# Decay rows of a gated delta rule, made once and loaded for each head, in a one-core encoder block

## The chip, the core and the metric

The kernel runs on one core of a Trainium2 chip. TensorE (PE) multiplies matrices from SBUF into PSUM; VectorE (DVE), ScalarE (ACT) and GpSimd (POOL) do element-wise work; SyncE (SP) issues most of the DMA transfers between DRAM and SBUF. The engines run side by side and meet only at semaphores. The metric is the time of one execution on the device in microseconds (us), as a median of several runs.

## The reference

One encoder block on 512 tokens of width 2048, in float32. After a layer norm, a joint input projection feeds two kinds of heads: eight heads of a gated delta rule with 128 channels for keys and values, and sixteen heads of sliding-window attention. One output projection joins them; a second layer norm, a mixture of 32 experts with top-2 routing, and a third layer norm follow. The part that matters here is the delta rule's decay:

```
gc = cumsum(g)                                  # over the tokens of a chunk, one row for each head
decay = exp(where(tril, gc[:, None] - gc[None, :], -inf))
L     = strict_tril(kb k^T) * decay
attn  = (q k^T) * decay
q_dec = q * exp(gc)
```

The decay matrix of a chunk needs the cumulated decay twice: as a column (a value for each row of the matrix) and as a row (a value for each column). The kernel takes chunks of 128 tokens, four for each head.

## The kernel before

Every projection of the first half is done strip by strip. A strip is 128 output columns of the input weight, 1 MB. SP loads it into one of two `raw` buffers (`strip_loads`, L602 to 606), ScalarE makes the rounded part `whi`, GpSimd the rest `wlo` (`lo`, L769), and TensorE does 16 k steps of three matmuls each (`k_steps`, L2031). Four strips belong to a head: q, k, v and the gate. SP loads a strip as soon as GpSimd is done with the one that had its buffer before.

The eight heads of the delta rule are worked in a software pipeline. While TensorE does the delta rule of head n (`gdn`, L2126), it is fed k steps of the next head's strips between the small products (`feed`), 64 k steps a round, so that each wait for another engine has matmuls to cover it. The round of head n goes: 12 k steps; transposes of L, A and v; 14 k steps; six levels of a block inverse with 3 k steps after each; two corner products of the inverse; a scan over the four chunks; then `keys(n + 1)` (L2100), the output norm and `queries(n + 1)` (L2114), which prepare the next head. After the last head TensorE goes on to the strips of the attention heads, the attention, the output projection, the router, and then the experts, whose weights stream through a ring of SBUF buffers.

The cumulated decay is made once for all heads ahead of the first round: TensorE multiplies a triangle of ones with the decays g of all 4 chunks and 8 heads (L2082; L2083 gives the totals), VectorE copies the result into the columns `tokpar` (L1375 to L1385). What each head then needs as a row is made for each head:

- `decay_columns(n)` (L1427, VectorE) spreads the head's four columns over a 128 x 512 tile `gb`.
- `keys(n)` (L2106 to 2109, TensorE) transposes the four 128 x 128 pieces of `gb` into the PSUM bank B2, between the transposes of k and the products k k^T, and signals `gc_row`.
- `decay_steps(n)` (L1430, VectorE) subtracts the column from the rows in B2, one instruction for each chunk, into the tile `dm`.
- `ahead(n)` (L945, ScalarE) makes exp(-dm), which GpSimd then masks, and the exponential of the rows in B2 for q (L955).
- In `gdn(n)` TensorE waits for both readers of B2 (`exp_row`, `diff`; L2129, L2130) before it writes the transposes of L there.

`gb` has the same SBUF address as the tiles `x64` and `zt64` of the block inverse. VectorE's order within a round (`iteration`, L1534) is: v, the output of the head before, the gate, the levels of the inverse with the next head's convolution taps between them, the corner of the inverse (L1500), `decay_columns`, the scan, k and q of the next head, `decay_steps`, the last two taps for v, the norms, and L and A of the next head. `keys(1)` and `queries(1)` stand alone after the strips of the first head, without a round to cover them.

Of the kernel before, what the change touches and what calls it, by code (L numbers as in the profile page):

```python
# [24 lines left out]
ACT = mybir.ActivationFunctionType  # L25
# [102 lines left out]
def build(nc, x, ln0_g, ln0_b, w_in, conv_w, a_log, dt_bias, gdn_norm_w, sinks, w_o, ln1_g, ln1_b,  # L128
# [11 lines left out]
    with ctx:  # L140
        def sem(name):
            return ctx.enter_context(nc.semaphore(name))

        def dram(name, shape, dt):
            return nc.dram_tensor(name, shape, dt).ap()

        h_scr = dram("h_scr", (S, D), F32)
        h1_scr = dram("h1_scr", (S, D), F32)
        slot_rows = dram("slot_rows", (E * CAP, 2), I32)
        h_scr_v = h_scr.rearrange("(t p) d -> p t d", p=P)  # L150
# [10 lines left out]
        def at(name, offset, shape, dt=F32):  # L161
            size = 4 * int(np.prod(shape[1:]))
            assert offset + size <= ARENA, (name, offset + size)
            placed[name] = offset + size
            return nc.alloc_sbuf_tensor_at(name, list(shape), dt, offset=base + offset)
# [34 lines left out]
        zt64 = at("zt64", ATT + 2 * KB * names.index("X") + KB, [P, TT, H])  # L200
        a64 = [at(f"a64_{i}", ATT + 2 * KB * names.index("A") + KB * i, [P, TT, H]) for i in range(2)]
        vn = at("vn", o, [P, P]); o += 512
        rr = at("rr", o, [P, P]); o += 512
        st = at("st", o, [P, P]); o += 512
        assert o <= CN, o

# [172 lines left out]
        taps = sem("taps")  # L379
        tanh_done = sem("tanh_done")  # L380
        silu = [sem(f"silu{j}") for j in range(4)]
        gb_ready = sem("gb_ready")
        kss_done = sem("kss_done")
        kn_step = sem("kn_step")
        kn_root = sem("kn_root")
        q_sq = sem("q_sq"); o_sum = sem("o_sum")
        gc_row = sem("gc_row"); exp_row = sem("exp_row"); diff = sem("diff"); dec_exp = sem("dec_exp"); dec = sem("dec")
        qd_done = sem("qd_done")
        gram_qk = sem("gram_qk"); LA_done = sem("LA_done")
        tr_ps = sem("tr_ps")  # L390
# [160 lines left out]
        def par(n, i):  # L551
            return tokpar[:, n - 1, i, :]
# [29 lines left out]
        def _(sp):  # L582
# [19 lines left out]
            def strip_loads(it, cols, js=range(4)):  # L602
                for j in js:
                    W(sp, strip_lo, 4 * it + j)
                    sp.dma_start(raw[slot(j)][:, :].rearrange("p (k n) -> p k n", k=KD),
                                 cols(j)).then_inc(raw_loaded[slot(j)], 16)


            def head_cols(it):
                return lambda j: w_in_v[:, :, bass.ds(it * P + j * HEADS * DK, P)]  # L610

            for t in range(TT):
                sp.wait_ge(ln_norm, t + 1)
                sp.dma_start(h_scr_v[:, t, :], xt[t][:, :]).then_inc(h_stored, 16)
            sp.wait_ge(strip_lo, 1)
            sp.dma_start(raw[slot(2)][:, :].rearrange("p (k n) -> p k n", k=KD), head_cols(0)(2)).then_inc(raw_loaded[slot(2)], 16)
            strip_loads(0, head_cols(0), js=[3])
            for it in range(1, HEADS):
                strip_loads(it, head_cols(it))
            strip_loads(HEADS, lambda j: w_in_v[:, :, C_BK + P * j:C_BK + P * (j + 1)])  # L620

            sp.wait_ge(silu[2], HEADS)
            sp.wait_ge(silu[3], HEADS)
# [248 lines left out]
        def _(act):  # L872
# [72 lines left out]
            def ahead(n):  # L945

                act.wait_ge(tr_ps, nth(n, 4, 0))
                W(act, kn_step, KN * (n - 1))
                for c in range(TT):
                    i = act.activation(T["LT"][:, c * P:(c + 1) * P], BS[:, c * P:(c + 1) * P], ACT.Square,  # L950
                                       accum_out=kn[:, K_SS, c:c + 1])
                i.then_inc(kss_done, 1)
                act.wait_ge(diff, 4 * n)
                act.activation(T["Ed"][:, :], T["dm"][:, :], ACT.Exp, scale=-1.0).then_inc(dec_exp, 1)
                act.activation(T["qd"][:, :], B2[:, :], ACT.Exp).then_inc(exp_row, 1)  # L955

            def key_root(n):
                act.wait_ge(kss_done, n)
# [325 lines left out]
        def _(dve):  # L1284
# [66 lines left out]
            def link(i):  # L1351
                n[0] += 1
                i.then_inc(bd_done, 1)
                dve.wait_ge(bd_done, n[0])
# [17 lines left out]
            dve.wait_ge(small_T, 4)  # L1372
            gcv = B0[:, 128:128 + TT * HEADS].rearrange("p (c n) -> p c n", c=TT)
            glv = B0[:, 256:256 + TT * HEADS].rearrange("p (c n) -> p c n", c=TT)
            link(dve.tensor_copy(w_(2), gcv))  # L1375
            link(dve.tensor_copy(w_(5), glv))
            link(dve.tensor_tensor(w_(4), w_(5), w_(2), ALU.subtract))
# [38 lines left out]
            def over(v):  # L1416

                return v.rearrange("p (c o) -> p c o", o=1).broadcast_to([P, TT, P])
# [5 lines left out]
            def mask(l, rows=slice(0, P)):  # L1424
                return wide(K_MASK + l * H, rows)

            def decay_columns(n):  # L1427
                dve.tensor_copy(gb[:, :, :], over(par(n, 2))).then_inc(gb_ready, 1)

            def decay_steps(n):  # L1430
                dve.wait_ge(gc_row, n)
                for c in range(TT):
                    dve.tensor_scalar(tiles("dm")[:, c, :], B2[:, c * P:(c + 1) * P], par(n, 2)[:, c:c + 1], 0.0,
                                      ALU.subtract, ALU.max).then_inc(diff, 1)

            def norms(n):
# [12 lines left out]
            def gdn1(n):  # L1449
                dve.wait_ge(dec, nth(n, 2, 0))  # L1450
                dve.wait_ge(gram_qk, nth(n, 2, 0))
                for c in range(TT):
                    i = dve.scalar_tensor_tensor(out=tiles("L")[:, c, :], in0=B0[:, c * P:(c + 1) * P],
                                                 scalar=kn[:, K_L, c:c + 1], in1=tiles("LT")[:, c, :],
                                                 op0=ALU.mult, op1=ALU.mult)
                i.then_inc(LA_done, 1)
                dve.wait_ge(gram_qk, 2 * n)
                dve.wait_ge(gc_row, n)
                dve.wait_ge(dec, 2 * n)
                dve.tensor_tensor(T["A"][:, :], B1[:, :], T["Ed"][:, :], ALU.mult).then_inc(LA_done, 1)  # L1460
                dve.wait_ge(LA_done, nth(n, 2, 0))
                for h in range(2):
                    i = dve.tensor_tensor(x64[HALVES[h], :, :], diag("L", h), mask(0, HALVES[h]), ALU.mult)
                i.then_inc(x_init, 1)
                dve.wait_ge(x_init, nth(n, 2, 0))
                dve.tensor_tensor(x64[:, :, :], wide(K_ID64), x64[:, :, :], ALU.subtract).then_inc(x_init, 1)
# [67 lines left out]
            def iteration(it, gdn=True, last=False):  # L1534
                if gdn:
                    act_silu(2, it)
                    if it > 1:
                        finish(it - 1)
                    act_silu(3, it)
                    values(it)  # L1540
                if not last:
                    conv(it, 0)
                for l in range(1, LEVELS):
                    if gdn:
                        level(l, it)
                    if not last and l > 3:
                        conv(it, 1, [l - 4])
                if gdn:
                    inverse_blocks(it)
                if not last:  # L1550
                    conv(it, 1, [2])
                if gdn:
                    corner_product(it)
                if not last:
                    conv(it, 1, [3])
                if gdn:
                    inverse_corner(it)
                if not last:
                    decay_columns(it + 1)

                def between(c):
                    if c < TT - 1 and not last:
                        conv(it, 2, [c - 1])

                if gdn:
                    scan(it, between)
                if not last:
                    act_silu(1, it + 1)
                if gdn:
                    output_squares(it)  # L1570
                if not last:
                    W(dve, o_sum, it)
                    act_silu(0, it + 1)
                    decay_steps(it + 1)
                    conv(it, 2, range(2 if gdn else 0, CONV))
                    norms(it + 1)
                    gdn1(it + 1)
# [436 lines left out]
        def _(pe):  # L2014
# [65 lines left out]
            pe.wait_ge(bd_done, BD_G)  # L2080
            g_all = wk[:, 1, :, :].rearrange("p c h -> p (c h)")
            mm(B0[:, 128:128 + TT * HEADS], tri, g_all, start=True, stop=True)  # L2082
            mm(B0[:, 256:256 + TT * HEADS], ones, g_all, start=True, stop=True).then_inc(small_T, 1)  # L2083

            def ch(name, c):
                return T[name][:, c * P:(c + 1) * P]
# [13 lines left out]
            def keys(n):  # L2100

                pe.wait_ge(silu[1], n)
                for c in range(TT):
                    i = pe.transpose(BS[:, c * P:(c + 1) * P], ch("k", c), ident)
                i.then_inc(tr_ps, 1)
                pe.wait_ge(gb_ready, n)  # L2106
                for c in range(TT):
                    i = pe.transpose(B2[:, c * P:(c + 1) * P], gb[:, c, :], ident)
                i.then_inc(gc_row, 1)
                for c in range(TT):  # L2110
                    i = mm(B0[:, c * P:(c + 1) * P], ch("k", c), ch("k", c), start=True, stop=True)
                i.then_inc(gram_qk, 1)
# [13 lines left out]
            def gdn(n, feed):  # L2126

                feed(12)
                pe.wait_ge(exp_row, n)  # L2129
                pe.wait_ge(diff, 4 * n)  # L2130
                pe.wait_ge(LA_done, nth(n, 2, 0))
                for c in range(TT):
                    i = pe.transpose(B2[:, c * P:(c + 1) * P], ch("L", c), ident)
# [481 lines left out]
```

## Time and profile before

| | before |
|---|---|
| median of 3 runs | 1912.63 us (1912.18 to 1913.05) |
| profiled execution, its own time | 1911.75 us |
| its span, first to last instruction | 1910.2 us |
| TensorE busy | 95% |
| VectorE busy | 53% |
| ScalarE busy | 33% |
| GpSimd busy | 20% |
| mean rate from and to DRAM | 263 GB/s |
| mean granted TensorE clock | 0.988 of full |

The profile's page cuts the span into 40 slices of 47.8 us, with the busy share of each engine in tenths. The timeline lists instructions by start and duration; matmuls overlap, so the distance from one group's start to the next is what a group costs in issue, and its duration is longer. An entry in square brackets is the time for which the engine had stood idle before, and what ended it.

### The profile page before, as it was taken

What the parts mean: (1) busy time and instruction counts of PE and PEld (TensorE: products, weight loads), DVE (VectorE), ACT (ScalarE), POOL (GpSimd) and SP (SyncE); (2) the same over time, 40 slices, a digit from 0 to 9 for tenths busy, and PEclk for the clock granted to TensorE, in tenths of its full rate; (3) what the DMA queues carried; (4) which work ended last, traced back from release to release, by engine and by line L of the source; (5) the groups of instructions that cost most, each with busy time, mean ns of one, the idle gap of its engine ahead of it and who ended that gap; (6) DMA issues with size and microseconds to landing.
All of it is one profiled execution on the core that took longest, in us unless ns stands there. A gap on an engine that the chain in (4) does not pass through costs nothing.

```text
span 1910.2 us, 24406 instructions
## 1 busy us (share of the span) xinstructions
PE 1810.4 (95%) x10038; PEld 1092.1 (57%) x10038; DVE 1012.4 (53%) x1666; ACT 635.7 (33%) x1052; POOL 377.5 (20%) x302
## 2 busy tenths in 40 slices
PE   6999999999999997999899999999999999999997
PEld 4778888888887776888633333333333333333332
DVE  7456655666543545433845454454545445454457
ACT  5323332343234555112323323223232322323234
POOL 0344333343334322554100000000000000000001
PEclk9999999999999998999899999999999999999998
DMA  8223222322223113525889999999999999999997
GB/s 277 76 67 85 57 59 68 88 67 67 67 75 88 45 67 132 182 97 202 317 345 427 426 427 427 426 428 426 428 427 426 428 426 426 428 425 427 426 426 332
DMA packets 147264, 503.30 MB, mean 263 GB/s; under 512 B 16680, under 2 KB 107048, under 8 KB 117840
## 3 DMA queue, kind: packets, MB, share of 16 engines
q1 hardware_dynamic: 142208, 492.67, 65.5%
q0 software_dynamic: 4944, 9.05, 1.3%
q8 instruction: 81, 1.33, 0.3%
q14 instruction: 31, 0.25, 0.0%
HBM read 496.84 MB, written 13.76 MB: 267 GB/s over the span
## 4 chain that ended last, share of the span: by engine, by line
PE 69%; DMA 21%; DVE 7%; ACT 2%; issue 1%; SPq 0%; POOLq 0%; DVEq 0%; POOL 0%; ACTq 0%
DMA ring<-in_w_up 21%; PE bank L2443 17%; PE bank L2019 11%; PE bank L2021 10%; PE bank L2020 10%; PE bank L2452 4%; PE bank L2416 4%; PE bank L2156 2%; PE bank L2161 1%; DVE att L1606 1%; DVE sc L1601 1%; DVE sc L1621 1%; PE bank L2472 1%; ACT sc L1073 1%; PE bank L2260 1%
## 5 line engine op out<-in xcount | busy, mean ns | idle before, releaser
L2443 PE MATMUL bank<-ring,xbT 128*64 128x512 f32 x2048 | 470.2, 602 | 36.1 <-DMA ring<-in_w_up 30.8
L774 POOL TENSOR_TENSOR wlo<-raw,whi 128x512 fp32r<-128x512 f32 x232 | 316.0, 1393 | 489.0 <-ACT whi L906 355.9
L1853 DVE TENSOR_TENSOR r<-r,bank 128x512 f32<-128x512 f32 x464 | 287.5, 682 | 179.8 <-PE bank L2416 179.8
L2443 PEld LDWEIGHTS bank<-ring,xbT 128*64 128x64 f32 x2048 | 145.8, 137 | 312.9 <-issue 311.1
L2019 PE MATMUL bank<-hTh,wlo 128*128 128x512 f32 x704 | 295.2, 419 | 0.1
L2021 PE MATMUL bank<-hTh,whi 128*128 128x512 f32 x704 | 276.2, 392 | 0.0
L2020 PE MATMUL bank<-hTl,whi 128*128 128x512 f32 x704 | 276.2, 392 | 0.0
L2452 PE MATMUL bank<-ring,hidT 128*64 128x512 f32 x976 | 216.3, 595 | 0.5 <-ACT hidT L1198 0.5
L822 POOL DMA_INDIRECT xb<-h_scr,idx_tok x32 | 33.8, 1055 | 837.9 <-PE bank L2428 828.5
L1858 DVE TENSOR_TENSOR yhl<-yw,yhl 64x512 fp32r<-64x512 f32 x120 | 82.7, 689 | 207.8 <-ACT yhl L1220 205.0
L906 ACT ACTIVATE whi<-raw 128x2048 fp32r<-128x2048 f32 x50 | 95.7, 1913 | 195.2 <-PE bank L2021 195.2
L1218 ACT ACTIVATE yw<-bank,wts_all 64x512 f32<-64x512 f32 x120 | 81.8, 681 | 233.5 <-PE bank L2452 231.2
L2019 PEld LDWEIGHTS bank<-hTh,wlo 128*128 128x128 f32 x704 | 133.0, 189 | 28.6 <-issue 3.3
L2021 PEld LDWEIGHTS bank<-hTh,whi 128*128 128x128 f32 x704 | 132.6, 188 | 28.8
L2020 PEld LDWEIGHTS bank<-hTl,whi 128*128 128x128 f32 x704 | 133.3, 189 | 21.0 <-issue 0.2
L2416 PE MATMUL bank<-yhl,place 128*128 128x512 f32 x480 | 144.2, 422 | 0.0
L2452 PEld LDWEIGHTS bank<-ring,hidT 128*64 128x64 f32 x976 | 67.3, 137 | 133.0 <-issue 132.4
L1196 ACT ACTIVATE hid<-bank 64x512 f32<-64x512 f32 x32 | 18.9, 590 | 368.4 <-PE bank L2443 368.4
L2416 PEld LDWEIGHTS bank<-yhl,place 128*128 128x128 f32 x480 | 80.8, 188 | 86.1 <-issue 73.0
L2019 PE MATMUL bank<-whi,mxl 128*128 128x512 f32 x256 | 99.7, 390 | 0.7 <-ACT mixT L1085 0.7
L2020 PE MATMUL bank<-wlo,mxh 128*128 128x512 f32 x256 | 99.6, 389 | 0.0
L2021 PE MATMUL bank<-whi,mxh 128*128 128x512 f32 x256 | 99.6, 389 | 0.0
(365 smaller groups left out, 1996.6 us busy)
## 6 DMA issues: line engine op xcount, KB each, us to landing
ring<-in_w_down SPq DMA_DIRECT2D x61, 2048.0 KB, 24.5
ring<-in_w_gate SPq DMA_DIRECT2D x59, 2048.0 KB, 25.5
ring<-in_w_up SPq DMA_DIRECT2D x59, 2048.0 KB, 21.5
raw<-in_w_in SPq DMA_DIRECT2D x44, 1024.0 KB, 5.6
raw<-in_w_o SPq DMA_DIRECT2D x16, 1024.0 KB, 5.1
ring<-in_w_gate SPq DMA_DIRECT2D x10, 1024.0 KB, 10.7
ring<-in_w_up SPq DMA_DIRECT2D x10, 1024.0 KB, 9.9
xt<-in_x SPq DMA_DIRECT2D x4, 1024.0 KB, 8.9
```

The costliest lines, as they stand in the source:

```text
L774: i = pool.tensor_tensor(wlo[sl][:, part, :], raw[sl][:, :].rearrange("p (k n) -> p k n", k=KD)[:, part, :], whi[sl][:, part, :].bitcast(F ...
L906: act.activation(whi[sl][:, :, :].rearrange("p k n -> p (k n)"), raw[sl][:, :], ACT.Copy).then_inc(strip_hi, 1)
L1218: act.activation(yw[lo_, q, :], rows, ACT.Copy, scale=wts_all[lo_, ORD[t]:ORD[t] + 1])
L1853: dve.tensor_tensor(v, v, comb_bank(q, tt)[:, :], ALU.add).then_inc(comb_done, 1)
L1858: dve.tensor_tensor(yhl[SLOTS:P, q, :], yw[SLOTS:P, q, :], yhl[SLOTS:P, q, :].bitcast(F32), ALU.subtract).then_inc(yw_split, 1)
L2019: mm(bank, lo_, rh, start=first, stop=False)
L2020: mm(bank, hi_, rl, start=False, stop=False)
L2021: return mm(bank, hi_, rh, start=False, stop=final)
L2156: i = mm(B1[r, c * H:(c + 1) * H], lhs, a, start=not l and not c, stop=True, skip_group_check=True)
L2416: mm(comb_bank(q, tt)[:, :], place[n % 2][:, tt * P:(tt + 1) * P], yhl[:, q, :], start=True, stop=True).then_inc(comb_ps, 1)
L2443: i = mm(GU[SLOTS * h:SLOTS * (h + 1), :], xT_[:, k, :], w[:, at_ * F:(at_ + 1) * F], start=k == 0, stop=k == KD - 1)
L2452: i = mm(DN[j][SLOTS * h:SLOTS * (h + 1), :], hidT[:, c, :], w[:, n0:n0 + F], start=c == 0, stop=c == KF - 1)
```

## The change

The triangle product is done a second time with its operands exchanged. The result has the cumulated decays as rows, one for each chunk and head: 32 rows of 128. VectorE copies them to SBUF (`g_rows`, at the address of the scan's tile `rr`), SP stores them to a DRAM tensor `g_scr`, and for each head SP loads the head's four rows onto all 128 partitions of `gb`. `decay_columns`, the four transposes a head and TensorE's waits for B2's readers are gone; VectorE's differences and ScalarE's exponential read `gb` in SBUF. SP's load for head n waits for the end of head n - 1's block inverse, whose tiles share `gb`'s address, and stands between the second and third strip load of a head.

```diff
+        g_scr = dram("g_scr", (TT, HEADS, P), F32)
...
+        g_rows = at("g_rows", o, [TT * HEADS, P]); o += 512
...
+            def decay_rows(n):
+                W(sp, zt_done, (LEVELS + 1) * (n - 1))
+                sp.dma_start(gb[:, :, :], g_scr[:, n - 1, :].partition_broadcast(P)).then_inc(g_loaded, 16)
...
-            for it in range(1, HEADS):
-                strip_loads(it, head_cols(it))
-            strip_loads(HEADS, lambda j: w_in_v[:, :, C_BK + P * j:C_BK + P * (j + 1)])
+            strip_loads(1, head_cols(1), js=[0])
+            sp.wait_ge(g_copied, 1)
+            sp.dma_start(g_scr.rearrange("c h p -> (c h) p"), g_rows[:, :]).then_inc(g_stored, 16)
+            sp.wait_ge(g_stored, 16)
+            decay_rows(1)
+            strip_loads(1, head_cols(1), js=[1, 2, 3])
+            for it in range(2, HEADS):
+                strip_loads(it, head_cols(it), js=[0, 1])
+                decay_rows(it)
+                strip_loads(it, head_cols(it), js=[2, 3])
...
+            strip_loads(HEADS, kv_cols, js=[0, 1])
+            decay_rows(HEADS)
+            strip_loads(HEADS, kv_cols, js=[2, 3])
...
-                act.activation(T["qd"][:, :], B2[:, :], ACT.Exp).then_inc(exp_row, 1)
+                act.activation(T["qd"][:, :], gb[:, :, :].rearrange("p c i -> p (c i)"), ACT.Exp).then_inc(exp_row, 1)
...
             dve.wait_ge(small_T, 4)
...
+            dve.tensor_copy(g_rows[:, :], B0[0:TT * HEADS, 384:384 + P]).then_inc(g_copied, 1)
...
-            def decay_columns(n):
-                dve.tensor_copy(gb[:, :, :], over(par(n, 2))).then_inc(gb_ready, 1)
-
             def decay_steps(n):
-                dve.wait_ge(gc_row, n)
+                dve.wait_ge(g_loaded, 16 * n)
                 for c in range(TT):
-                    dve.tensor_scalar(tiles("dm")[:, c, :], B2[:, c * P:(c + 1) * P], par(n, 2)[:, c:c + 1], 0.0,
+                    dve.tensor_scalar(tiles("dm")[:, c, :], gb[:, c, :], par(n, 2)[:, c:c + 1], 0.0,
                                       ALU.subtract, ALU.max).then_inc(diff, 1)
...
-                if not last:
-                    decay_columns(it + 1)
...
-            mm(B0[:, 256:256 + TT * HEADS], ones, g_all, start=True, stop=True).then_inc(small_T, 1)
+            mm(B0[:, 256:256 + TT * HEADS], ones, g_all, start=True, stop=True)
+            mm(B0[0:TT * HEADS, 384:384 + P], g_all, tri, start=True, stop=True).then_inc(small_T, 1)
...
-                pe.wait_ge(gb_ready, n)
-                for c in range(TT):
-                    i = pe.transpose(B2[:, c * P:(c + 1) * P], gb[:, c, :], ident)
-                i.then_inc(gc_row, 1)
...
-                pe.wait_ge(exp_row, n)
-                pe.wait_ge(diff, 4 * n)
```

## Rows read from the trace of the kernel before

**Rows 1.** The page's 40 slices: TensorE and the DMA engines, busy tenths.
```profile
PE   6999999999999997999899999999999999999997
...
DMA  8223222322223113525889999999999999999997
```
**Rows 2.** Table by stretches: stretch, length, busy us (instructions) of each engine, clock, DMA.
```profile
149.71:521.11 371.40, 371.40 (x2835) 303.43 (x2834) 231.67 (x385) 122.78 (x206) 143.48 (x108) 1.00 0.26 69
```
**Rows 3.** Waits of SP's queue, 860 to 1000 us: total, times, longest.
```profile
SPq L677 <- PE bank L2021: 17.3, 4, 8.9
```
**Rows 4.** Timeline of TensorE, key preparation of head 2: start, us, what.
```profile
148.46 0.60 PE L2108 MATMUL bank<-cst,gb 128*128 128x128 f32 x4
148.90 1.06 PE L2111 MATMUL bank<-gd_k 128*128 128x128 f32 x8
149.71 0.47 PE L2019 MATMUL bank<-hTh,wlo 128*128 128x512 f32 x1
```
**Rows 5.** Groups by line: busy us, mean ns of one, idle before.
```profile
L2108 PE MATMUL bank<-cst,gb 128*128 128x128 f32 x32 | 4.8, 273 | 0.0
```
**Rows 6.** Timeline of TensorE at the start of head 1.
```profile
86.12 0.63 PE L2104 MATMUL bank<-cst,gd_k 128*128 128x128 f32 x4 [2.10 <-DVE gd_k L1407]
...
100.73 0.66 PE L2143 MATMUL bank<-cst,gd_v 128*128 128x128 f32 x4 [1.04 <-DVE gd_v L1407]
```
**Rows 7.** Timeline of VectorE at the start of head 1.
```profile
73.13 0.19 DVE L1375 COPY wk<-bank 128x32 f32<-128x32 f32 x1 [11.68 <-PE bank L2083]
...
85.29 0.69 DVE L1407 SCALAR_TENSOR_TENSOR gd_k<-th,half 128x512 f32<-128x512 f32 x1 [0.36 <-ACT th L943]
85.89 0.69 DVE L1407 SCALAR_TENSOR_TENSOR gd_q<-th,half 128x512 f32<-128x512 f32 x1
87.23 1.13 DVE L1433 TENSOR_SCALAR gd_dm<-bank,tokpar 128x128 f32<-128x128 f32 x4 [0.65 <-PE bank L2108]
...
98.92 1.75 DVE L1407 SCALAR_TENSOR_TENSOR gd_v<-th,half 128x512 f32<-128x512 f32 x1
```
**Rows 8.** Table by stretches behind TensorE's first wait; the clock stands third from the end.
```profile
87.00:91.00 4.00, 4.00 (x21) 3.91 (x20) 3.67 (x8) 0.00 (x0) 0.00 (x0) 0.57 0.33 82
```
**Rows 9.** Timelines of SP's queue, VectorE and TensorE around head 3's preparation.
```profile
83.28 0.37 SPq L605 DMA_DIRECT2D raw<-in_w_in  x1
...
196.42 0.42 DVE L1502 TENSOR_SCALAR gd_XT<-bank 64x256 f32<-64x256 f32 x1 [1.66 <-PE bank L2174]
...
207.64 1.79 DVE L1407 SCALAR_TENSOR_TENSOR gd_k<-th,half 128x512 f32<-128x512 f32 x1
...
208.90 0.37 SPq L605 DMA_DIRECT2D raw<-in_w_in  x1
...
209.93 0.60 PE L2104 MATMUL bank<-cst,gd_k 128*128 128x128 f32 x4
...
211.40 1.12 DVE L1433 TENSOR_SCALAR gd_dm<-bank,tokpar 128x128 f32<-128x128 f32 x4
...
219.25 1.78 DVE L1407 SCALAR_TENSOR_TENSOR gd_v<-th,half 128x512 f32<-128x512 f32 x1
...
224.57 0.60 PE L2143 MATMUL bank<-cst,gd_v 128*128 128x128 f32 x4
```
**Rows 10.** DMA issues: target, queue, KB each, median us to landing.
```profile
g<-in_ln_g SPq DMA_DIRECT2D x2, 1024.0 KB, 11.2
...
dist<-in_att_consts SPq DMA_DIRECT2D x1, 384.0 KB, 4.8
...
cwraw<-in_conv_w SPq DMA_DIRECT2D x1, 48.0 KB, 2.1
```
**Rows 11.** Instructions of single lines: duration ns min/median/max, first and last start.
```profile
L1394 DVE TENSOR_SCALAR half<-xp,cw x24: 476/1128/1511, 75.2 to 510.7; 128x512 f32<-128x512 f32 x24
L1433 DVE TENSOR_SCALAR gd_dm<-bank,tokpar x32: 340/341/351, 87.2 to 521.7; 128x128 f32<-128x128 f32 x32
L1514 DVE COPY st<-bank x8: 292/292/292, 137.9 to 571.2; 128x128 f32<-128x128 f32 x8
```

More of the change, by code:

```diff
@@ L202, in build @@
         vn = at("vn", o, [P, P]); o += 512
-        rr = at("rr", o, [P, P]); o += 512
+        rr = at("rr", o, [P, P])
+        g_rows = at("g_rows", o, [TT * HEADS, P]); o += 512
         st = at("st", o, [P, P]); o += 512
@@ L381, in build @@
         silu = [sem(f"silu{j}") for j in range(4)]
-        gb_ready = sem("gb_ready")
+        g_copied = sem("g_copied"); g_stored = sem("g_stored"); g_loaded = sem("g_loaded")
         kss_done = sem("kss_done")
@@ L386, in build @@
         q_sq = sem("q_sq"); o_sum = sem("o_sum")
-        gc_row = sem("gc_row"); exp_row = sem("exp_row"); diff = sem("diff"); dec_exp = sem("dec_exp"); dec = sem("dec")
+        exp_row = sem("exp_row"); diff = sem("diff"); dec_exp = sem("dec_exp"); dec = sem("dec")
         qd_done = sem("qd_done")
@@ L617, in _, with kv_cols @@
             strip_loads(0, head_cols(0), js=[3])
-            for it in range(1, HEADS):
-                strip_loads(it, head_cols(it))
-            strip_loads(HEADS, lambda j: w_in_v[:, :, C_BK + P * j:C_BK + P * (j + 1)])
+            strip_loads(1, head_cols(1), js=[0])
[8 more added lines that the diff above has]
+                strip_loads(it, head_cols(it), js=[2, 3])
+            def kv_cols(j):
+                return w_in_v[:, :, C_BK + P * j:C_BK + P * (j + 1)]
+            strip_loads(HEADS, kv_cols, js=[0, 1])
+            decay_rows(HEADS)
+            strip_loads(HEADS, kv_cols, js=[2, 3])
             sp.wait_ge(silu[2], HEADS)
@@ L1457, in gdn1 @@
                 dve.wait_ge(gram_qk, 2 * n)
-                dve.wait_ge(gc_row, n)
                 dve.wait_ge(dec, 2 * n)
```

## The prediction

> **What bounds the kernel now.** I read the page's slices first. TensorE (PE) is at nine tenths or more almost throughout, the DMA engines only from slice 20 on [rows 1]: two halves, a projection and attention half that TensorE paces, and an expert half that the weight stream paces. The change lies in the first. The table by stretches then shows the six rounds of heads 2 to 7, from one key preparation to the next: 371.40 us, of which PE is busy for 371.40, 61.90 us a round [rows 2]. So a stall there is not to be won: a round gets shorter only by what TensorE no longer has to issue. The list of SP's waits then shows what starts the second half: the first weight loads (L677) wait for the last output-projection matmuls (L2021) [rows 3]. What TensorE saves in the first half therefore moves the start of the stream, and with it the end. All later steps wait for events, none for a clock time, so I let the saving pass one to one.
>
> **Part 1, the transposes.** In the round shown the four decay transposes start at 148.46 us and the key products behind them at 148.90: the four cost 0.44 us of issue [rows 4]. The 273 ns that the group view gives for one of the 32 is its latency, most of it under its neighbours [rows 5]; I take the distance of the starts. Heads 2 to 8 make 7 x 0.44 = 3.08 us. The three waits that leave TensorE with it (copy made, exponential made, differences made) ended no idle time in rounds where PE is never idle, and count nothing.
>
> What is late next if TensorE comes 0.44 us earlier to what follows? The norm product needs VectorE's sum and the query products need the new q; in the head of [rows 9] q is started before the decay differences that begin at 211.40, so both are ready when the next 12 feed steps begin. The nearest cover is ahead of the transposes: the key tile is ready at 207.64 + 1.79 = 209.43 and is used at 209.93, 0.5 us of slack [rows 9]. It is not made smaller, since VectorE loses work and gains none there. If it were gone, it would cost up to those 0.5 us a round.
>
> **Part 2, the start of head 1,** the one place where TensorE waits on the chain that is edited. Added on TensorE is one product with 128 columns: four such products take 149.71 - 148.90 = 0.81 us [rows 4], so 0.20. Added on VectorE is one copy of 32 x 128 from PSUM: between the 0.19 us of a 128 x 32 copy [rows 7] and the 0.29 us of a 128 x 128 copy [rows 11]; I take 0.21, since neighbours overlap by some 0.08 us. From there VectorE, ScalarE and GpSimd form one chain without slack: it ends in the k tile at 85.29, for which TensorE waits 2.10 us [rows 6, 7]. So the restart moves from 86.12 to 86.53. The column copy that is dropped ahead of the k tile gives nothing here, because k waits for ScalarE's tanh (0.36 us idle). Behind the restart 0.44 us of transposes are gone: TensorE's further work moves by 0.41 - 0.44, in effect zero.
>
> The next wait is for v: TensorE stood 1.04 us before the value transposes at 100.73, released by the tile that VectorE began at 98.92 [rows 6, 7]. That chain runs through the decay differences. Before, they began at 87.23, having waited 0.65 us for the transposes; now they begin when q is done, 85.89 + 0.69 + 0.41 = 86.99, so 0.24 us earlier. They also read SBUF instead of PSUM. No row shows that form at 128 columns. From PSUM it takes 341 ns; the same operation on 512 columns in SBUF takes 476 ns undisturbed [rows 11], four times the columns for 1.4 times the time. Bounds: as dear as 476 ns, four of them lose 0.54 us; at half the present cost they gain 0.55 us (start distances of (1.13 - 0.34) / 3 = 0.26 us [rows 7] cut to 0.13). Between these I stay with the row nearest in operation and place, scaled down: some 280 ns, a gain of 0.25 us. Everything behind it on VectorE up to v is a chain without a hole, so v comes 0.24 + 0.25 = 0.49 us earlier, and TensorE's wait shrinks from 1.04 to 0.55. Bounds of this head: from 0.3 us lost (dear reads, 0.54 - 0.24) to 1.07 us won (wait gone).
>
> The Trainium skill has a rule on this read ("VectorE: DVE Perf Modes", Why PSUM operands drop a tier, and the cycle table of the section on the TRN2 errata): a one-source fp32 operation may run two elements a cycle from SBUF, one from PSUM, with a smaller fixed part in SBUF. Worked out from its table, an estimate, that is 127 ns against 258 ns, 0.52 us for the four, and the sum below would be 0.27 us larger. The row's 341 ns for the PSUM form is already above the table.
>
> **Part 3, the clock in head 1.** After the wait of 2.10 us the granted clock fell to half for some 3.4 us (a mean of 0.57 of full between 87 and 91, so a loss of 0.43 x 4 = 1.7 us) [rows 8]. That is 1.2 instead of 2.4 GHz. With a wait of 2.3 us I expect the same stretch; if it vanishes 1.7 us are won, if it comes twice 1.7 us are lost. Both stay as ends.
>
> **Part 4, the loads.** Store and load of the rows: a small transfer landed after 2.1 us, one of 384 KB after 4.8 [rows 10]; the load of 256 KB lies between, taken 3.5. For head 1 the copy is done near 73.6; the store lands by 76, the load by 80, used at 87.0: 7 us of cover. For later heads the load waits for the corner of the inverse on the head before, done at 196.42 + 0.42 = 196.84; landed by 200.4, it is used at 211.40 [rows 9]: 11 us of cover. On SP's queue only the next strip load stands behind it. That one was issued at 208.90, held by GpSimd [rows 9], so the new wait, over at 196.84, delays nothing; in head 1 the store's round trip is over by 76 and the next strip load was issued at 83.28. Cost zero. The column copy that leaves VectorE in the later heads gives zero too: a load in its place only has to be there by 211.40. ScalarE's exponential now reads SBUF; VectorE uses it well after the differences, and TensorE's wait for v has 3.5 us of cover (below).
>
> [...]
>
> **Sum.** 3.08 + 0.49 + 0.00 = 3.6 us. The profiled execution took 1911.75 us (span 1910.2 and 1.55 around it) and becomes 1908.2. The median of the runs, 1912.63, lies 0.88 above it; applied there: 1909.0.
>
> **Rivals.** *The weight stream hides it* (time 1912.6, chance 0.11). For: from slice 20 on the DMA engines are full [rows 1], and the last 900 us can't be compressed. Against: their first load waits for TensorE [rows 3]; it would take a part of the stream that starts on its own.
> *Each transpose counts at its duration* (1903.5; chance 0.06): 32 x 0.273 = 8.7 us, plus the 0.49. Against are the distances of [rows 4].
> *The broadcast lands late* (slower; chance 0.07). Place: VectorE's wait for the load ahead of the decay differences, with the convolution's last taps, the norms and all of head n's preparation queued behind it; TensorE waits for these after its 12 feed steps. It decides once the load takes longer than 211.40 - 196.84 = 14.6 us and the cover behind it is used up: v is ready at 219.25 + 1.78 = 221.03 and used at 224.57, 3.5 us later [rows 9]; together 18.1 us. A broadcast of 1024 KB landed after 11.2 us in the full stream [rows 10]; this is a quarter of it in a thin one, so it speaks against. A load of 19 us would lose 7 x 0.9 = 6.3 us against before, less the 0.5 of head 1: 1918.4; one of 25 us would lose 48, a time near 1960.
> *The forecast*, 1909.0: chance 0.76; its own range is 1906.8 (v wait gone and the half-clock stretch gone: 3.08 + 1.07 + 1.7 = 5.85) to 1911.5 (dear reads and a second stretch: 3.08 - 0.3 - 1.7 = 1.08).
>
> **How the numbers follow.** The range of 1906.8 to 1911.7 holds nearly all of the forecast's 0.76 and, of the stream's 0.11, the part in which some of the saving survives. About 0.2% is what a measurement of this kernel can tell from no change: 3.83 us, so faster means below 1908.8. The forecast lies just short of that bound; from the bounds of head 1 and the clock I give 0.42 of it to the far side: 0.76 x 0.42 = 0.32, and with the long transposes 0.06 faster is 0.38. Same is 0.76 x 0.58 + 0.11 = 0.55. Slower is 0.07.
>
> **What would show it.** Rounds of 61.46 us with PE never idle show part 1 right; 61.90 or more show it wrong. The wait before the k transposes of head 1 should be some 2.3 us, that before v 0.5 us; four differences should take 0.8 us instead of 1.1. VectorE must show no wait ahead of the differences, and SP's strip loads should keep their places to the rounds. The first weight load should come 3.6 us earlier and so should the end. Idle TensorE ahead of the L transposes, or a first weight load earlier without an earlier end, would make the prediction wrong.

## The result, and the profile after

| | before | after |
|---|---|---|
| median | 1912.41 us (1910.73 to 1915.18, 6 runs) | 1902.22 us (1901.02 to 1905.52, 6 runs) |
| profiled execution, its own time | 1911.75 us | 1902.13 us |
| its span | 1910.2 us | 1900.6 us |

The ratio is 0.9943 (95% interval 0.9932 to 0.9953): the change saves 10.2 us where 3.6 were forecast, and the time lies below the range. A second set of five runs of the changed kernel gave 1901.3 us, 0.9941 (0.9928 to 0.9954).

The page of after, its busy times and the two slice rows that answer to [rows 1], looks like that of before:

```profile
PE 1804.1 (95%) x10008; PEld 1088.8 (57%) x10008; DVE 1006.5 (53%) x1659; ACT 635.6 (33%) x1052; POOL 375.0 (20%) x302
...
PE   6999999999999997999999999899999999999997
...
DMA  8323222332223123535899999999999999999998
```

The part of the kernel that was changed did what the forecast said. The stretch from the key preparation of head 2 to that of head 8 (it answers to [rows 2]; stretch, length, busy time and instructions of PE, PEld, DVE, ACT, POOL, clock, DMA) is 368.96 us, 61.49 a round, with TensorE still never idle:

```profile
147.19:516.15 368.96, 368.96 (x2810) 300.92 (x2808) 227.89 (x378) 122.93 (x205) 143.40 (x108) 1.00 0.28 74
```

So where are the other 6 us? I cut both executions at four points that both have: the key preparation of head 8, a branch in TensorE's program ahead of the experts, the first matmul of expert 2, and the end. All times in us; the third column is another execution of the changed kernel.

| stretch | before | after | after, again |
|---|---|---|---|
| start to the keys of head 8 | 519.43 | 516.15 | 516.1 |
| from there to the branch | 426.88 | 428.04 | 426.46 |
| branch to expert 2 | 32.12 | 25.37 | 25.26 |
| expert 2 to the end | 931.75 | 930.99 | 931.07 |

The first line is the change as forecast (-3.3). The third, -6.8, lies 430 us behind the last edited instruction. There TensorE's timeline shows, first in before, then in after (start, us, instruction; in brackets the idle time ahead of it and what ended it):

```profile
945.53 1.87 PE L2428 MATMUL bank<-cst,xb 128*128 128x128 f32 x8
952.57 9.93 PE L2443 MATMUL bank<-ring,xbT 128*64 128x512 f32 x34 [5.16 <-issue]
```

```profile
943.83 1.39 PE L2437 MATMUL bank<-cst,xb 128*128 128x128 f32 x8
945.66 10.55 PE L2452 MATMUL bank<-ring,xbT 128*64 128x512 f32 x47 [0.44 <-DVE xbT L1883]
```

Before, TensorE stood 5.16 us ahead of the first expert matmul. The releaser is "issue": no semaphore ended that wait. In after there are 0.44 us, and they end with the tile that the matmul reads. What follows the wait differs too. The first 8 us of expert matmuls, of before and of after (columns as above):

```profile
952.57:960.57 8.00, 8.00 (x26) 2.68 (x28) 4.37 (x2) 0.00 (x0) 0.00 (x0) 0.69 0.19 44
```

```profile
945.66:953.66 8.00, 8.00 (x37) 3.06 (x39) 8.00 (x5) 0.00 (x0) 0.99 (x1) 1.00 0.90 329
```

After the idle 5 us TensorE begins the experts at a mean granted clock of 0.69 (part of it at 1.2 instead of 2.4 GHz), with 26 matmuls in 8 us instead of 37. From the branch to the first expert matmul before takes 4.8 us more (6.26 and 1.47), and its first expert, begun at the lower clock, takes 2.0 us more (25.86 and 23.90); together these are the 6.8 us.

### The profile page after: what moved, and what is told of

Its sections match the earlier page's. It is cut to its first block, busy times and chain, and to the rows that moved or that the text cites. A ratio compares the mean times of both kernels' runs of the same rounds, so it can differ in the third digit from the quotient of the medians.

```text
span 1900.6 us, 24340 instructions
## 1 busy us (share of the span) xinstructions
PE 1804.1 (95%) x10008; PEld 1088.8 (57%) x10008; DVE 1006.5 (53%) x1659; ACT 635.6 (33%) x1052; POOL 375.0 (20%) x302
## 4 chain that ended last, share of the span: by engine, by line
PE 69%; DMA 22%; DVE 7%; ACT 2%; issue 1%; SPq 0%; POOLq 0%; POOL 0%; DVEq 0%; ACTq 0%
DMA ring<-in_w_up 21%; PE bank L2452 17%; PE bank L2033 11%; PE bank L2035 10%; PE bank L2034 10%; PE bank L2461 4%; PE bank L2425 4%; PE bank L2165 2%; PE bank L2170 1%; DVE sc L1615 1%; DVE att L1620 1%; DVE sc L1635 1%; PE bank L2257 1%; PE bank L2481 1%; ACT sc L1092 1%; PE bank L2269 1%
```

## Experiments: the code behind a branch

TensorE's program has, ahead of the experts, a block for the case that an expert has more tokens than slots (`with pe.If(most > SLOTS)`, L2583 of before). Here it isn't taken: TensorE branches over it to the first expert. The trace's records show the branch at 946.31 us of the span in before, and that it lasts 6.10 us there; in after it lasts 0.38 us. The DMA table of 945.5 to 949.9 us holds no transfer of instructions, and that of the stretch behind it, up to 951.5 us, holds one, of 16 KB; both tables of before, packets, MB and share of the 16 engines for each queue:

```profile
q1 hardware_dynamic: 223, 1.70, 92.8%
q0 software_dynamic: 73, 0.13, 7.5%
```

```profile
q1 hardware_dynamic: 41, 0.21, 32.8%
q0 software_dynamic: 68, 0.07, 12.9%
q8 instruction: 1, 0.02, 3.8%
```

The packet begins 3.71 us after the start of the branch, when the weight loads on q1 that fill the DMA engines have nearly drained; 2.55 us later the first expert matmul starts.

*Theory 1*: TensorE waits for the code behind the branch. How much of it is loaded already depends on where it lies in the program, and the change took 68 instructions out ahead of it (20,514 on record instead of 20,582; most are the 32 transposes, a weight load and a product each). *Theory 1a*: the fetch is late because it queues behind weight loads; *1b*: it isn't, the place alone counts. *Rival 2*: the change itself saves 10 us, by timing or clock. The tests shift TensorE's code with idle instructions, waits for the first load of x (it is there some 6 us into the span), at the head of its program, and touch nothing else (two such waits make one instruction, hence the factor 2).

**after_pad68.** The changed kernel, its code back in the place that it had before:

```diff
         def _(pe):
             mm = pe.matmul
+            for _ in range(2 * 68):
+                pe.wait_ge(ld_x[0], 16)
```

> The kernel after, with 68 semaphore waits more at the head of TensorE's program, on a semaphore that is long satisfied, under the first 15.8 us in which TensorE waits for its data. TensorE issues 68 instructions less in the kernel after than in the kernel before, so its expert code stands here where it stood before. Theory 1, code place: the wait of some 5 us that no engine ends comes back ahead of the first expert matmul, with a half-clock stretch behind it; time 1902.2 + 5 + 2 = about 1909, the projection rounds unchanged at 61.5. Theory 2, the rest of the gain comes from the timing of the weight transfers, which the 3.3 us of the first half shifted: place of code does not matter, time 1902.

Measured: 1908.37 us, 0.9987 (0.9977 to 0.9997). The wait is back at 5.49 us, in TensorE's timeline of this kernel:

```profile
949.32 13.05 PE L2454 MATMUL bank<-ring,xbT 128*64 128x512 f32 x50 [5.49 <-issue]
```

With the code in its old place the whole change is worth some 4 us (0.6 to 4.4 by the ratio's interval). Theory 1 holds and rival 2 falls.

**before_pad100.** The kernel before with 100 such instructions, so that its experts' code moves instead.

> The kernel before with 100 such idle waits at the head of TensorE's program; nothing else is changed. Theory 1, code place: the 5 us wait ahead of the first expert matmul is gone, 1912.4 - 7 = about 1905.5, rounds still 61.9. Theory 2, timing of transfers: 1912.4, wait unchanged.

Measured: 1905.50 us, 0.9965 (0.9951 to 0.9979), although its first matmul starts 1 us later than before. Its timeline shows that nothing but the operand is waited for:

```profile
947.39 13.95 PE L2445 MATMUL bank<-ring,xbT 128*64 128x512 f32 x64 [0.39 <-DVE xbT L1869]
```

Idle instructions alone make the kernel before 6.8 us faster (1912.3 to 1905.5). In the records its fetch begins 5.64 us ahead of the branch. Against this kernel, also free of the wait, the change's 1902.2 us are 3.3 less.

**after_dead.** The changed kernel with 100 idle instructions and, in every key preparation, four transposes of a constant that nobody reads:

```diff
+                for c in range(TT):
+                    pe.transpose(B2[:, c * P:(c + 1) * P], ident, ident)
```

> The kernel after with four transposes of a constant put back in each key preparation (their result is not read) and 100 idle waits at the head, so that the expert code does not stand where it stood in the kernel before. Theory 1: only the issue comes back, 7 x 0.41 to 0.44 = 3 us, time 1905; rounds 61.9; no 5 us wait. Theory 3, the transposes cost more than their issue (all of the 10 us are theirs): 1911 or 1912.

Measured: 1905.37 us, 0.9964 (0.9952 to 0.9977), no wait at the experts, and rounds of 371.56 / 6 = 61.93 us:

```profile
146.98:518.54 371.56, 371.56 (x2833) 303.43 (x2832) 228.15 (x378) 122.99 (x205) 143.50 (x108) 1.00 0.28 73
```

That is before_pad100 again: without the transposes' absence nothing of the change is left. The rows from DRAM win little by themselves.

**after_pad20, after_pad40, after_pad120.** The changed kernel with 20, 40 and 120 idle instructions.

> The kernel after with 20 idle waits at the head of TensorE's program. Theory 1: by the places at which the instruction queue of the trace fetched code, the first expert instruction stands some 27 instructions ahead of the end of a block in the kernel after; 20 more leave it in the same block, so 1902, no wait. Theory 4, any shift of TensorE's program or later start of it costs the time: 1907 or more.

> The kernel after with 40 idle waits at the head of TensorE's program. With 20 it issued 12 expert matmuls, each with its weight load, before it waited 2.2 us; theory 1 has 4 instructions left here, so 2 matmuls, then a wait of 4 to 5 us; time 1907 to 1908.

> The kernel after with 120 idle waits at the head of TensorE's program. The places with a wait so far lie at 20 to 68 more than the kernel after; the ones without at 0 and at 164 to 168. If the places with a wait are a short stretch (as long as the jump over the unused code is over one block) this one has no wait and 1902; if the stretch reaches past 120, a wait of 5 us and 1908.

Measured: 1905.05 us (0.9963, 0.9949 to 0.9977); 1908.18 (0.9974, 0.9964 to 0.9985); 1905.34 (0.9948, 0.993 to 0.9966). The first was a miss that taught most. With 20 the wait comes in the midst of the first expert, after 12 matmuls; with 40 after 2, as the timelines of the two show:

```profile
945.22 2.80 PE L2454 MATMUL bank<-ring,xbT 128*64 128x512 f32 x12
950.22 6.23 PE L2454 MATMUL bank<-ring,xbT 128*64 128x512 f32 x28 [2.20 <-issue]
```

```profile
944.01 1.07 PE L2454 MATMUL bank<-ring,xbT 128*64 128x512 f32 x2
948.89 7.40 PE L2454 MATMUL bank<-ring,xbT 128*64 128x512 f32 x22 [3.81 <-issue]
```

20 instructions more are 10 matmuls fewer, a weight load and a product each: the loaded code ends at a fixed place, and the pad moves the experts towards it. Extrapolated, the unpadded kernel has 22 matmuls before that place. At 0.22 us each (47 in 10.55 us in after) the 10 that it has more than after_pad20 last 2.2 us, which is just the wait of after_pad20. So by this estimate the changed kernel only just covers its fetch, which begins 3.90 us after the branch. Its records show that place: the matmuls of the first expert start in pairs, some 0.01 us apart, up to the 22nd, which starts 0.42 us after its partner (0.31 in after_again), and the expert takes 23.90 us (23.79). In after_late, described below, where the fetch begins 1.13 us after the branch, no pair breaks and the expert takes 23.45 us.

With 120 the wait is absent: the fetch begins 3.52 us ahead of the branch. That kernel still missed the 1902 expected. Part of this is its late start. In the trace's records the idle instructions begin at 6.11 us and take 0.11 us each, so 120 of them end at 19.1 us, and the first matmul starts at 19.19 us instead of the 15.84 of after:

```profile
19.19 0.28 PE L2041 MATMUL bank<-cst,gb_rows 32*128 32x32 f32 x1 [19.19 <-issue]
```

By the keys of head 8 1.5 us of that are left (517.69 and 516.15). From there to the branch the profiled execution, at 1907.3 us the slowest of four that begin at 1901.7, lost another 3.1 (431.14 and 428.04), with a mean clock of 0.57 from 735 to 747 us. Such padding serves to compare kernels; it isn't free.

The Trainium skill says that code is fetched in 16 KB lines of 256 instructions ("Advanced Engine Details and Errata", ISA Cache). The trace agrees: the transfers are 16 KB, and the page of after counts 81 of them for 20,514 instructions on record, 253 each.

**after_pad68_late, before_late, after_late.** Why does the fetch start so late? Two loads of 1 MB into the tile `once` are issued at 943.44 us in before, 2.9 us ahead of the branch. Here SP holds them until the first expert's input is written; in before_late they are issued at 950.06 us, 2.0 us behind the start of the branch:

```diff
             sp.wait_ge(fetch_issued, 1)
+            sp.wait_ge(logits, LG_B)
+            sp.wait_ge(xT_d, 2)
             first(10)
-            sp.wait_ge(logits, LG_B)
             first(11)
```

> The kernel after with 68 idle waits at the head of TensorE's program (expert code where the kernel before had it), and SP's two last 1 MB loads for the first expert (L677 in the kernel before, used some 25 us later) held until VectorE has the first expert's rows, so that they are not under way at TensorE's branch. Theory 1a, the code block is fetched after the branch and its transfer queues behind the weights under way: the fetch starts at once, the wait ahead of the first expert matmul falls from 5.5 us to 1 or less, time near 1902 to 1903. Theory 1b, the 3.6 to 3.9 us between branch and fetch belong to TensorE's sequencer: wait and time stay at 5.5 us and 1908.

> The kernel before with the same two loads held. Theory 1a: the fetch starts 1 us after the branch in place of 3.7 us, the wait ahead of the first expert matmul falls from 5.2 to about 2.5 us and the half-clock stretch behind it shortens, 1908 to 1910 us, so that holding two loads alone wins a quarter of what the change won. Rival 1b (the wait is set by the place of the code alone): 1912 to 1913 us with a wait of 5 us.

> The kernel after with the same two loads held back, without the idle waits. No wait on code there to be won: 1902 if the held loads cost nothing, which their use 25 us later lets expect; 1904 to 1907 if the stream behind them starts by as much later as they do (some 4 us).

> The changed kernel with its last two 1 MB weight loads held until the experts' input is written, so that the fetch after TensorE's branch finds a shorter queue. In the changed kernel the fetch costs no wait, so by theory 1a (the fetch stands behind the weights) the time should not change, 1902 us, except by the attention's half-clock stretch (1.2 us between its short and its long form): 1900.5 to 1903. Rival: the two held loads come late for the experts, 1903 to 1906 us.

> The changed kernel as it is, timed beside the other two. Both theories: 1902 us (1901 to 1905), no wait ahead of the first expert matmul.

Measured: after_pad68_late 1904.35 us (0.9946, 0.993 to 0.9963), 4.0 under after_pad68; before_late 1909.65 (0.9984, 0.9976 to 0.9993), 2.9 under before. In both the fetch begins 1.02 us after the branch instead of 3.64 and 3.71, and the wait is about halved, where 1 us or less and 1902 to 1903 us were expected of after_pad68_late. From the branch to expert 2 the two take 2.7 and 3.1 us less. TensorE in before_late, and in after_pad68_late:

```profile
951.98 10.50 PE L2444 MATMUL bank<-ring,xbT 128*64 128x512 f32 x40 [2.74 <-issue]
```

```profile
947.74 8.78 PE L2455 MATMUL bank<-ring,xbT 128*64 128x512 f32 x32 [2.84 <-issue]
```

1a holds: the weights cost the fetch 2.6 to 2.7 us. The other half of the wait is there with the loads held too. Where the code is there in time, holding the loads wins nothing: after_late gave 1900.82 us (0.9937, 0.9915 to 0.9958) and, timed again beside the changed kernel (1901.3), 1901.76 (0.994, 0.9926 to 0.9953). As its fetch begins earlier, it should, by the estimate above, add a margin against the next change of the code's length; that wasn't tried. No version clearly beats the changed kernel.

| kernel | fetch after the branch | wait ahead of or within expert 1 | branch to expert 2 |
|---|---|---|---|
| before_pad100 | -5.64 | none | 24.94 |
| after | 3.90 | none | 25.37 |
| after_pad20 | 3.86 | 2.20 | 27.10 |
| before_late | 1.02 | 2.74 | 29.01 |
| after_pad40 | 3.76 | 3.81 | 31.99 |
| after_pad68 | 3.64 | 5.49 | 31.78 |
| before | 3.71 | 5.16 | 32.12 |

All in us; a wait counts here if it is put down to "issue". In before_pad100 a second packet begins 3.90 us after the branch, and no wait follows it. The longer waits cost more than themselves. Between before_pad100 and before lie 7.18 us: 4.77 are the longer wait (5.16 instead of 0.39 for the operand), and the other 2.41 lie in the first expert, which before begins with 4.9 us at half clock (by the trace's clock records up to 957.5 us).

**The clock.** The attention's half-clock stretch is no part of the change. Two executions of the changed kernel, 717 to 739 us, first the one of the result, then after_again:

```profile
717.00:739.00 22.00, 16.14 (x104) 13.64 (x104) 16.05 (x28) 13.92 (x45) 1.80 (x2) 0.56 0.15 49
```

```profile
717.00:739.00 22.00, 13.62 (x109) 10.84 (x110) 15.88 (x27) 15.30 (x46) 1.72 (x2) 0.84 0.16 49
```

One program, a mean clock of 0.56 and of 0.84 there, and 1.6 us between them from head 8 to the branch (428.04 and 426.46). So the +1.2 us in that line of the first table needs no cause in the change; it is within what one program shows from one execution to the next.

## Why the prediction was wrong

**The step that failed** is "All later steps wait for events, none for a clock time, so I let the saving pass one to one". One wait was for neither: it ended with the arrival of code. Its length depends on the number of instructions ahead of it, which the change lowered by 68. With that place held as before, the change moved the time from 1912.3 to 1908.4 us (after_pad68), and with the wait absent on both sides from 1905.5 to 1902.2; forecast were 3.6. The forecast's sum was that of the change, and the result is that sum and some 6.5 us (10.2 less 3.3 to 3.9) of a stall and its slow clock, the first of which was there to be read in before: 5.16 us with the releaser "issue". I asked what holds TensorE where the edit stands, and of the second half only when it starts.

That the 3.6 us come so close to what the change itself is worth is partly luck: seven rounds gave some 2.9 us where 3.08 were forecast, and head 1 gave 0.84 where 0.49 were.

**Part 1** held. The transposes are gone from the timeline of after, which answers to [rows 4]: the key products follow 0.43 us after the key transposes and the feed 0.82 after those:

```profile
147.19 0.60 PE L2119 MATMUL bank<-cst,gd_k 128*128 128x128 f32 x4
147.62 1.06 PE L2122 MATMUL bank<-gd_k 128*128 128x128 f32 x8
148.44 0.48 PE L2033 MATMUL bank<-hTh,wlo 128*128 128x512 f32 x1
```

A round gained 0.41 us, not 0.44 (61.90 to 61.49).

**Part 2**: the direction held, the size didn't. Head 1 gained 0.84 us by the next key preparation (148.03 to 147.19), where 0.49 were forecast. VectorE's rows of after, to be read against [rows 7]:

```profile
86.03 0.68 DVE L1427 SCALAR_TENSOR_TENSOR gd_q<-th,half 128x512 f32<-128x512 f32 x1
86.64 0.87 DVE L1450 TENSOR_SCALAR gd_dm<-gb,tokpar 128x128 f32<-128x128 f32 x4
87.42 0.48 DVE L1414 TENSOR_SCALAR half<-xp,cw 128x512 f32<-128x512 f32 x1
...
98.05 1.75 DVE L1427 SCALAR_TENSOR_TENSOR gd_v<-th,half 128x512 f32<-128x512 f32 x1
```

The differences began at 86.64 and not at 86.99: I added q's full 0.69 us, though successive operations overlap (q to differences is 0.61), and the shift of the restart. The restart itself moved from 86.12 to 86.27, 0.15 instead of 0.41; but it differs between executions, 85.54 to 86.12 over before and its variants and 85.98 to 86.57 over after and its variants (without after_pad120, which starts late), so the term can't be read from one pair. The next key preparation spreads likewise, 147.63 to 148.29 and 146.90 to 147.50, so the 0.84 is that of one pair too. The wait ahead of the restart was 2.16 us (2.3 forecast). The four differences took 0.78 us to VectorE's next operation instead of 1.04 (87.23 to 88.27 in before), close to the gain of 0.25 forecast. In this kernel's rows on the tile `gb` one took 278 ns (280 forecast):

```profile
L1450 DVE TENSOR_SCALAR gd_dm<-gb,tokpar x32: 275/278/282, 86.6 to 518.2; 128x128 f32<-128x128 f32 x32
L616 SPq DMA_DIRECT2D gb<-g_scr x8: 366/366/367, 74.8 to 503.1; - x8
...
DMA to landing us min/median/max: 4.4/4.5/5.6
```

From the Trainium skill ("VectorE: DVE Perf Modes", Why PSUM operands drop a tier, and the cycle table of the section on the TRN2 errata) the prediction worked out an estimate of 127 ns. The measured 278 ns decide against it: reading SBUF is cheaper than the 341 ns from PSUM, by a fifth and not by half.

**Part 3** put 1.7 us on either end of the range, for a half-clock stretch of head 1 that is gone or comes twice. Its absence won nothing. In the profile of after the half-clock stretch of head 1 is gone, in after_again it is there (mean clock 1.00 and 0.57 from 86 to 90 us). TensorE's value transposes in the two:

```profile
99.85 0.66 PE L2152 MATMUL bank<-cst,gd_v 128*128 128x128 f32 x4 [2.11 <-DVE gd_v L1427]
```

```profile
99.80 0.65 PE L2153 MATMUL bank<-cst,gd_v 128*128 128x128 f32 x4 [0.55 <-DVE gd_v L1428]
```

They start at the same time. A faster TensorE only waits longer for v: 2.11 us instead of 0.55, the latter being the wait that I had forecast for an unchanged clock. VectorE's chain sets that time.

**Part 4** held. The load landed in 4.5 us, at most 5.6 (3.5 forecast), and VectorE shows no wait for it: the differences of head 1 begin as soon as q allows, 0.61 us behind its start. The cover, forecast at 7 and 11 us, was 7 us in head 1 and 10 us in head 3. The broadcast of 1024 KB that the prediction puts in the full stream wasn't there: the two were issued at 750.5 and 794.7 us, ahead of the expert weights, and landed after 7.2 and 15.2 us.

**Rivals.** The broadcast was not late, the stream did not hide the saving (expert 2 to the end is 931 to 932.4 us in every profile), and the transposes count at their distance (that rival's time is 1903.4 us by its own terms, not 1903.5). What was missing is a rival on the faster side that isn't in the edited part. The first weight load came at 881.23 us instead of 883.35, and at 879.57 in after_again, 2.1 and 3.8 us earlier around the 3.6 forecast. The difference between these two arises in the attention's stretch of different clock.

**Open.** I didn't settle why 2.3 to 3.0 us pass between the beginning of the fetch and the first matmul that needed it, nor what decides the length of the attention's half-clock stretch from one execution to the next.

## What to carry to other kernels

List the waits of the bounding engine over the whole span, with their releasers, before asking what an edit is worth: here a wait on "issue" of several us at a branch hung on the length of the program ahead of it, and any edit that adds or removes instructions there may move it. When a change gives more or less than its own stretch shows, restore the code's length with idle instructions and compare again. Time TensorE's clock by where the chain ends: the slow stretch of head 1, ahead of a wait for VectorE, cost nothing.

## What the runs showed of the hardware

- In before, TensorE's branch over a block that isn't taken cost 5.2 us of wait and 2 to 2.4 us of lower clock; its own record lasts 6.10 us, against 0.38 us in after. The 16 KB fetch behind it began 3.6 to 3.9 us after the branch while 1 MB loads filled the DMA engines, and 1.0 to 1.7 us after it where they were held.
- The same program gives half-clock stretches of different length in one place: mean clocks of 0.56 and 0.84 over the same 22 us, worth 1.6 us.
- 100 or 120 idle instructions at the head of TensorE's program delay its first matmul from 15.8 to 16.84 and 19.19 us; each takes 0.11 us in the records, beginning some 6 us into the span. With 68 they are done at 13.3 us and the first matmul isn't delayed (15.78).
